# A hybrid decoder layer on eight cores: three gate tiles as the last loads, and rows spread from columns by TensorE

### What does this kernel compute?

```python
mod = jax.nn.silu(c) @ w_ada + b_ada                 # c: one vector of 2048
shift, scale, gate = jnp.split(mod, 3, axis=-1)      # 2048 each
u = x * (1 + scale[:, None, :]) + shift[:, None, :]
h = u @ w_in                                         # widths up to 8704
...
y_pool = _pool_mixer(p_in, w_pool_grp, pool_scale) * jax.nn.silu(p_gate)
y_attn = _sliding_window_attention(q, k, v, sinks) * jax.nn.silu(a_gate)
g_pool, g_attn = jnp.split(jax.nn.sigmoid(g_merge), N_BRANCHES, axis=-1)
merged = g_pool * (y_pool @ w_pool_up) + g_attn * (y_attn @ w_attn_up)
out = merged @ w_out
return _layernorm(DEEPNORM_ALPHA * x + gate[:, None, :] * out, ln_g, ln_b)
```

### What was edited?

Of the 16 gate columns, twelve are loaded among the first 36 tiles of the second phase, one after tile 50, and three behind the last weight tile, the very last of them in four parts. All weight tiles are loaded whole and split, also the last ones. A column becomes a row in one step: TensorE multiplies the column, read 128 times with stride zero as the stationary operand, with the identity. The last output chunk is copied from PSUM by ScalarE and gated, added and summed up in two halves, with the gate row read from PSUM.

```diff
-TAIL_PARTS = (2, 2, 2, 2, 4, 4)
-TAIL = len(TAIL_PARTS)
-WHOLE = (("out", 2, 3), ("out", 3, 3))
+HALF = NB // 2
+LAST_PARTS = 4
+OUT_COLS = (slice(0, NB), slice(NB, 2 * NB), slice(2 * NB, 3 * NB), slice(3 * NB, 3 * NB + HALF),
+            slice(3 * NB + HALF, D))
...
-GATE_AFTER = (2, 5, 8, 10, 13, 15, 17, 19, 21, 23, 25, 27, 30, 33, 36, 39)
+GATE_AFTER = (2, 5, 8, 11, 14, 17, 20, 23, 26, 29, 32, 35, 50)
...
+STREAM += [("mod", _n) for _n in range(2 * NK + len(GATE_AFTER), 3 * NK)]
...
-AT_GATE = (47, 49, 51, 53)
+AT_GATE = (38, 41, 44)
...
-                tail = tile[1] - (NW - TAIL) if tile[0] == "w" else -1
-                if tail < 0:
+                if tile == ("mod", 3 * NK - 1):
+                    for i in range(LAST_PARTS):
+                        sp.dma_start(raw[:, n % RAW, part_cols(i)], source(tile)[:, part_cols(i)]
+                                     ).then_inc(part_landed[i], 16)
+                else:
                     sp.dma_start(raw[:, n % RAW], source(tile)).then_inc(landed[n % RAW], 16)
-                else:
-                    for i, cols in pieces(tile[1]):
-                        sp.dma_start(raw[:, n % RAW, cols], source(tile)[:, cols]
-                                     ).then_inc(part_landed[i], 16)
...
-        @block.gpsimd
-        def _(pool):
-            def repeat(dst, col):
-
-                n = col.shape[1]
-                return nc.gpsimd.tensor_copy(dst.rearrange("p (k n) -> p k n", k=n),
-                                             col.unsqueeze(2).broadcast_to([P, n, P]))
...
+            act.wait_ge(w_used, used("out", 3, 3))
+            nc.scalar.copy(last_out, ps[:, 3]).then_inc(out_copied, 1)
             act.wait_ge(var_made, 1)
...
+            def last_mod_column():
+
+                n = 3 * NK - 1
+                for i in range(LAST_PARTS):
+                    part = raw[:, slot(("mod", n)), part_cols(i)]
+                    dve.wait_ge(part_landed[i], 16)
+                    wait(dve, mod_part, i)
+                    first = bias[:, n:n + 1] if i == 0 else mod_sum[:, i - 1:i]
+                    total = mod[:, n:n + 1] if i == LAST_PARTS - 1 else mod_sum[:, i:i + 1]
+                    nc.vector.tensor_tensor_reduce(out=part, in0=part, in1=c2[:, part_cols(i)], scale=0.5, scalar=first,
+                                                   op0=ALU.mult, op1=ALU.add, accum_out=total
+                                                   ).then_inc(mod_made if i == LAST_PARTS - 1 else mod_part, 1)
...
             def gated(n):
 
-                dve.wait_ge(w_used, used("out", n, 3))
-                dve.wait_ge(row_copied, n + 1)
+                cols = OUT_COLS[n]
+                width = cols.stop - cols.start
                 wait(dve, z_made, n)
-                nc.vector.tensor_tensor(m_attn, ps[:, n], gate_row[:, n * NB:(n + 1) * NB], ALU.mult
-                                        ).then_inc(zg_made, 1)
+                if n < 3:
+                    dve.wait_ge(w_used, used("out", n, 3))
+                    dve.wait_ge(row_copied, n + 1)
+                    product, row = ps[:, n], gate_row[:, cols]
+                else:
+                    dve.wait_ge(out_copied, 1)
+                    dve.wait_ge(row_done, n + 1)
+                    product, row = last_out[:, (n - 3) * HALF:(n - 2) * HALF], ps[:, 10 - n, 0:HALF]
+                nc.vector.tensor_tensor(m_attn[:, 0:width], product, row, ALU.mult).then_inc(zg_made, 1)
...
+            for n in range(2 * NK + len(GATE_AFTER), 3 * NK - 1):
+                mod_column(n)
             statistics(1)
             statistics(2)
-            gated(3)
-            residual(3)
-            statistics(3)
+            last_mod_column()
+            for n in (3, 4):
+                gated(n)
+                residual(n)
+                statistics(n)
...
+            def spread(bank, at, column):
+
+                return nc.tensor.matmul(ps[:, bank, at * P:(at + 1) * P], column.broadcast_to([P, P]), ident[:],
+                                        start=True, stop=True)
...
             def spread_gate(n):
 
-                pe.wait_ge(spread_made, n + 1)
+                pe.wait_ge(mod_made, 2 * NK + 4 * n + 4)
                 pe.wait_ge(ya_made, 2)
                 wait(pe, row_copied, n - 1)
                 for j in range(4):
-                    ins = turn(6 + n % 2, j, spread[:, (4 * n + j) * P:(4 * n + j + 1) * P])
+                    c = 2 * NK + 4 * n + j
+                    ins = spread(6 + n % 2, j, mod[:, c:c + 1])
+                ins.then_inc(row_done, 1)
+
+            def spread_last_gate(half):
+
+                pe.wait_ge(mod_made, 3 * NK - 2 + 2 * half)
+                pe.wait_ge(row_copied, 2 + half)
+                for j in range(2):
+                    c = 3 * NK - 4 + 2 * half + j
+                    ins = spread(7 - half, j, mod[:, c:c + 1])
                 ins.then_inc(row_done, 1)
...
-                if WEIGHTS[m] in WHOLE:
-                    pe.wait_ge(m_raw_made, 1)
-                    for i, cols in pieces(m):
-                        pe.wait_ge(part_landed[i], 16)
-                        for kk in range(cols.start // NB, cols.stop // NB):
-                            ins = nc.tensor.matmul(ps[:, bank], m_raw[:, kk * P:(kk + 1) * P],
-                                                   raw[:, slot(("w", m)), kk * NB:(kk + 1) * NB], start=False,
-                                                   stop=last and kk == KT - 1)
-                    ins.then_inc(w_used, 1)
-                    continue
```

More of the change, by code:

```diff
@@ L140, in hybrid_layer @@
         small = sb("small", [P, 4, NH])
-        stats = sb("stats", [P, 4, 6])
+        stats = sb("stats", [P, D // HALF, 6])
         ln_c = sb("ln_c", [P, 8])
+        mod_sum = sb("mod_sum", [P, LAST_PARTS])
         arena = sb("arena", [P, 10752])
@@ L177, in hybrid_layer @@
         m_attn = arena[:, 7168:7680]
[L178 to L183, removed]
+        last_out = arena[:, 7680:8192]
         ps = ctx.enter_context(nc.psum_tensor("ps", [P, 8, NB], F32))
@@ L188, in hybrid_layer @@
         cols_landed = sem("cols_landed")
-        pscale_rep_made = sem("pscale_rep_made")
-        spread_made = sem("spread_made")
         x_landed = [sem(f"x_landed{n}") for n in range(4)]
@@ L194, in hybrid_layer @@
         wg_landed = sem("wg_landed")
-        part_landed = [sem(f"part_landed{n}") for n in range(sum(TAIL_PARTS))]
+        part_landed = [sem(f"part_landed{n}") for n in range(LAST_PARTS)]
         ident_landed = sem("ident_landed")
-        c_rep_made = sem("c_rep_made")
         c_spread = sem("c_spread")
@@ L205, in hybrid_layer @@
         ln_copied = sem("ln_copied")
-        ln_rep_made = sem("ln_rep_made")
         c_tanh = sem("c_tanh")
@@ L209, in hybrid_layer @@
         bias_made = sem("bias_made")
+        mod_part = sem("mod_part")
         mod_made = sem("mod_made")
@@ L246, in hybrid_layer @@
         m_hi = sem("m_hi")
-        m_raw_made = sem("m_raw_made")
         m_lo = sem("m_lo")
@@ L250, in hybrid_layer @@
         row_copied = sem("row_copied")
+        out_copied = sem("out_copied")
         zg_made = sem("zg_made")
@@ L278, in ln_bank, with part_cols @@
         def ln_bank(n):
-            return 2 + n % 4
+            return (6 + n) % 8
+        def part_cols(n):
+            return slice(n * TILE // LAST_PARTS, (n + 1) * TILE // LAST_PARTS)
         def used(*tile):
             return INDEX[tile] + 1
[L286 to L292, removed]
-            if WEIGHTS[m] in WHOLE:
[L295 to L299, removed]
         block = ctx.enter_context(nc.Block())
@@ L363, in split_w @@
             def split_w(m):
[L365 to L369, removed]
+                wait_landed(act, ("w", m))
                 if m - HI >= N1:
                     act.wait_ge(w_used, m - HI + 1)
[L372 to L376, removed]
+                nc.scalar.copy(hi[:, m % HI], raw[:, slot(("w", m))]).then_inc(w_hi, 1)
             act.wait_ge(cols_landed, 16)
@@ L385, in _ @@
                 act.wait_ge(pscale_spread, n + 1)
-                nc.scalar.copy(pscale[:, n * NB:(n + 1) * NB], ps[:, n]).then_inc(pscale_made, 1)
+                nc.scalar.copy(pscale[:, n * NB:(n + 1) * NB], ps[:, 4 + n]).then_inc(pscale_made, 1)
             for n in range(8):
@@ L463, in split_m @@
                 act.wait_ge(w_used, used("in", 12, QUARTERS - 1))
-                if n == 3:
-                    nc.scalar.mul(m_raw, ps[:, 4 + n % 2], 0.5).then_inc(m_raw_made, 1)
                 nc.scalar.mul(m_t[:, 0, 4 * n:4 * n + 4].rearrange("p c t -> p (c t)"), ps[:, 4 + n % 2], 0.5
@@ L488, in _ @@
                 steps.setdefault(UP0 + 4 * n + 8, []).append(lambda n=n: split_m(n))
-                steps.setdefault(min(AT_GATE[n] + 2, NW - N1 - 1), []).append(lambda n=n: gate_to_row(n))
+            for n in range(3):
+                steps.setdefault(AT_GATE[n] + 2, []).append(lambda n=n: gate_to_row(n))
```

(68 more changed lines are left out.)

### What did one profiled run look like?

How to read it: one execution, slowest core, us unless ns; L and a number is a source line. 1 busy time by engine, 2 the same in 40 slices (tenths; PEclk the granted TensorE clock), 3 DMA queues, 4 the chain that set the end, 5 groups by cost and what they waited for, 6 DMA issues and landing times.

```text
span 505.8 us, 4078 instructions; the slowest of 8 cores (500.5 to 505.8 us)
## 1 busy us (share of the span) xinstructions
PE 399.4 (79%) x1564; PEld 262.5 (52%) x1564; DVE 336.7 (67%) x324; ACT 188.7 (37%) x197; POOL 8.4 (2%) x11
## 2 busy tenths in 40 slices
PE   2578876696778588877799878997778999998990
PEld 2433322232223233655567666875656878676760
DVE  2445266444625641975999888788867789987966
ACT  2500000000000003563675653545646677666520
POOL 3000000000000000000000000020000000000000
PEclk9878988898889879899799998999897999999997
DMA  7999999999999999999999999999999999999912
GB/s 207 305 328 334 339 342 334 343 334 332 336 341 333 321 342 338 339 336 336 340 329 342 329 341 343 336 334 327 341 321 339 341 343 336 337 339 309 299 39 83
DMA packets 24642, 160.19 MB, mean 317 GB/s; under 512 B 2992, under 2 KB 3120, under 8 KB 6320
## 3 DMA queue, kind: packets, MB, share of 16 engines
q1 hardware_dynamic: 23760, 157.42, 92.7%
q10 hardware_dynamic: 864, 2.53, 2.0%
HBM read 158.89 MB, written 1.05 MB: 316 GB/s over the span
## 4 chain that ended last, share of the span: by engine, by line
DMA 57%; PE 29%; DVE 8%; ACT 3%; SPq 1%; issue 1%; DVEq 0%
DMA raw<-w_in 47%; DMA raw<-w_up 7%; PE ps L733 6%; DVE lo L525 5%; PE ps L781 5%; PE ps L735 5%; PE ps L734 5%; DMA raw<-w_out 4%; ACT hi L376 3%; PE ps L793 1%; PE ps L942 1%; PE ps L783 1%; PE ps L786 1%; PE ps L861 1%; DVE arena L575 1%
## 5 line engine op out<-in xcount | busy, mean ns | idle before, releaser
L525 DVE TENSOR_TENSOR lo<-raw,hi 128x2048 fp32r<-128x2048 f32 (+2 forms) x80 | 170.1, 2134 | 57.5 <-ACT hi L376 57.3
L376 ACT CAST hi<-raw 128x2048 fp32r<-128x2048 f32 (+2 forms) x80 | 141.9, 1780 | 120.6 <-DMA raw<-w_in 86.2
L516 DVE CUSTOM_DVE_ANT_0 raw<-raw,c,columns_sb 128x2048 f32<-128x2048 f32 x48 | 112.8, 2350 | 91.4 <-DMA raw<-w_mod 91.3
L733 PE MATMUL ps<-hi,u_own 128*128 128x512 f32 x232 | 99.4, 428 | 35.1 <-DVE lo L525 35.0
L781 PE MATMUL ps<-raw,x_in 128*128 128x512 f32 x128 | 79.5, 779 | 47.5 <-DMA raw<-w_in 36.5
L734 PE MATMUL ps<-lo,u_own 128*128 128x512 f32 x232 | 94.6, 408 | 0.0
L735 PE MATMUL ps<-hi,u_own 128*128 128x512 f32 x232 | 94.4, 407 | 0.0
L781 PEld LDWEIGHTS ps<-raw,x_in 128*128 128x128 f32 x128 | 30.6, 251 | 90.6 <-DMA raw<-w_in 55.1
L733 PEld LDWEIGHTS ps<-hi,u_own 128*128 128x128 f32 x232 | 46.2, 199 | 56.1 <-DVE lo L525 27.6
L398 ACT CAST u_own<-x_in 128x128 fp32r<-128x128 f32 x16 | 4.8, 298 | 136.6 <-DVE x_in L542 136.6
L735 PEld LDWEIGHTS ps<-hi,u_own 128*128 128x128 f32 x232 | 46.0, 198 | 10.5
(11 more groups left out here) (90 smaller groups left out, 214.0 us busy)
## 6 DMA issues: line engine op xcount, KB each, us to landing
raw<-w_in SPq DMA_DIRECT2D x68, 1024.0 KB, 18.4
raw<-w_mod SPq DMA_DIRECT2D x48, 1024.0 KB, 20.1
raw<-w_up SPq DMA_DIRECT2D x16, 1024.0 KB, 17.5
raw<-w_out SPq DMA_DIRECT2D x10, 1024.0 KB, 17.7
raw<-w_out SPq DMA_DIRECT2D x8, 512.0 KB, 16.3
x_in<-xt ACTq DMA_DIRECT2D x4, 512.0 KB, 10.8
raw<-w_out SPq DMA_DIRECT2D x8, 256.0 KB, 14.0
arena<-w_grp SPq DMA_DIRECT2D x1, 1024.0 KB, 16.9
```

The source lines that it names most:

```text
L376: nc.scalar.copy(hi[:, m % HI, cols], raw[:, s, cols]).then_inc(w_hi, 1)
L516: nc.vector.tensor_tensor_reduce(out=tile, in0=tile, in1=c2[:], scale=0.5, scalar=bias[:, n:n + 1], op0=ALU.mult, op1=ALU.add, accum_out=m ...
L525: nc.vector.tensor_tensor(lo[:, s, cols], raw[:, s, cols], hi[:, m % HI, cols].bitcast(F32), ALU.subtract).then_inc(w_lo, 1)
L733: nc.tensor.matmul(ps[:, bank], a_hi, w_hi_part, start=first, stop=False)
```

### What were the times without the change?

| what | before |
|---|---|
| time, median of 3 runs | 513.69 us (507.23 to 515.8) |
| profiled execution: its own time / span of the slowest core | 507.54 us / 505.8 us |
| spans of the eight cores | 500.5 to 505.8 us |
| TensorE busy | 399.4 us (79%) |
| VectorE busy | 336.7 us (67%) |
| ScalarE busy | 188.7 us (37%) |
| GpSimd busy | 8.4 us (2%) |
| read from memory | 158.89 MB, 316 GB/s over the span |
| share of the chain that ended last | DMA 57%, TensorE 29%, VectorE 8% |

### Faster or slower?

Run time stayed within half a per cent, down by 0.49%.

| what | before | after |
|---|---|---|
| time, median of 17 runs each | 508.79 us (506.90 to 517.88) | 505.79 us (504.58 to 507.60) |
| ratio after / before | | 0.9951, 95% interval 0.9932 to 0.9970 |
| profiled execution: own time / span of the slowest core | 507.54 / 505.8 us | 504.58 / 502.8 us |
| TensorE's last weight product ends, mean of the eight cores | 490.75 us | 481.90 us |
| VectorE's aggregation starts, mean of the eight cores | 493.11 us | 490.99 us |

The change makes the kernel faster by half a per cent, about 2.5 us by the ratio. The ratio leaves out disturbed executions, of which the kernel before had several, so it is nearer to 1 than the two medians are. The three executions of before that were known ahead are among the 17; their median, 513.69, lies above that of the 17, 508.79.

The account below looks back on a forecast made before the run. Loads were taken to bound the kernel nearly everywhere, with VectorE setting the new end: 492.7 against 496.18 gains 3.5 us, thin loads perhaps one more. So 4.5 us off 513.69 gives 509 us, range 502 to 514.5.

Parts of the forecast that it names:

- Weight tiles three tiles, 9.4 us, earlier, TensorE following into idle time: Weight stream from about the 27th tile: weight tiles land 9.4 us earlier; 17 us of TensorE idle time can absorb that.
- End of TensorE at 482.5, last split done near 479.5: Tail: TensorE ends near 484.4, or 482.5 if the last two tiles take 2.7 us each; last split some 3 us earlier.
- The rest of the change as a small gain: Whole kernel with gate tiles at their old places: all but the load order gains little, ratio to before 0.9985.
- The work put behind the last split, to 490: VectorE's tail: two columns at 2.35 us each, products and statistics about 3, last column in parts about 2.8; gives 490.
- VectorE and not the load sets the end: At the end: VectorE's 490 us is later than the loads' 484 plus the last part (0.7), so VectorE decides.
- Two half rounds of 2.6 us: Just before the aggregation: two half-width rounds of three operations take about 2.6 us, giving 492.7 against 496.18.
- One more microsecond from the thin loads: Loads at 455 to 480 us, running at 263 to 300 GB/s: perhaps one more us of gain.
- Rows made by TensorE alone give nothing at the start: At the start: no gain from rows made by TensorE alone, since the first column starts when its tile lands.
- The base: The kernel before's median of 513.69 us, from which 4.5 us were taken to give 509 us.

### Why was the prediction right?

The forecast was a small gain within 2%: 4.5 us, 509 us, range 502 to 514.5. Measured were 505.79 us and a gain of half a per cent, 2.5 us by the ratio (3.0 by the medians). Direction and range held; the gain was put some 2 us too high, and one figure on the way, 490 us for the end of VectorE's added work, held only because errors cancelled.

Main cause of the outcome: three gate tiles moved behind the weights let TensorE finish 8.85 us earlier (mean end of its last product 490.75 to 481.90 us), but their columns are VectorE work that stands behind the last split, and VectorE then runs 12.25 us on all eight cores, with no pause above 0.15 us, before it can aggregate. Two more such operations put there raised the stretch to 16.79 us and the ratio to before from 0.9959 to 1.0071; leaving two out lowered it to 0.9895 (on another chip). With the gate tiles put back to their old places, the last one in a single load, the kernel was slower than before, 1.0034 (1.0008 to 1.0059). The same kernel with three late gate tiles, also in single loads, had 0.9950 on that chip: the order is what gained, 4.2 us, and the rest of the change lost part of it.

Point by point:

- Weight tiles three tiles, 9.4 us, earlier, TensorE following into idle time. Right. On the slowest core the last weight tile landed at 476.67 us instead of 485.87 and TensorE's last product ended at 484.0 instead of 493.8; TensorE took up the work between 300 and 400 us (93.86 us busy instead of 84.38), and not in the hundred before, which the forecast had read for it (84.21 instead of 82.81).
- End of TensorE at 482.5, last split done near 479.5. Late by 1.5 and 1.4 us: 484.0 and 480.9. This step failed. The forecast took 9.4 us off TensorE's old end and then 1.8 more, because twelve short products would replace eight slow ones (3.59 us) in each of the last two chunks. That holds while TensorE's own work sets its end, as it did before: it ran without idle time from 467.35 to 493.87 us, and the last tile, landed at 485.87, waited for it until 490.24. In after the landing sets it: landed at 476.67, then 1.9 us of ScalarE, 2.3 of VectorE, and 3.0 of TensorE, whose weight loads had waited 0.51 us for the split; 7.3 to 7.5 us in all on each core. Of the 1.8 us only the last tile's 3.0 instead of 3.59 could count.
- The rest of the change as a small gain. Failed too: with the old order and all else changed, the kernel was slower than before (1.0034). Part of that is the copy of the last products and the two half rounds, 1.2 us between TensorE's end and the aggregation (3.54 against 2.36). The rest of the loss stays open. On the same chip TensorE ended 7.7 to 8.4 us behind the last landing with split tiles and 3.7 to 7.1 with before's tail (6.4 to 8.0 in the trace of before itself), which points at the split of the last tiles; but these are one execution each, and no kernel changed the split, the whole loads or the halves alone.
- The work put behind the last split, to 490. The last part's result was there at 490.08, but that is luck. The start was 1.4 us later than forecast, the last column in four parts took 3.37 us instead of 2.8, the two whole columns 4.54 instead of 4.9; and the products and statistics put off, taken at 3 us, were four statistics of 1.32 us in all, as the products of the third chunk had been dealt with before the last split. The errors cancel.
- VectorE and not the load sets the end. Right: on every core the last part had landed before VectorE took up the first (484.15 against 486.71 on the slowest), and one load instead of four parts made the stretch 1.1 us shorter (12.25 to 11.14), where a load at the end would have made it longer. But the load is near: with two columns left out only some 3 of 4.5 us came back (across chips), and VectorE waited 1.04 us for a gate tile.
- Two half rounds of 2.6 us. They took 3.02; the aggregation started at 493.10 against 492.7 forecast.
- One more microsecond from the thin loads, read as 263 to 300 GB/s (the slices of before go from 209 to 421 there). The rate did rise, to 337 GB/s from 455 to 470 us against 310, but no gain of it is left to see: the last landing moved by 9.2 us on the slowest core, not by more than the 9.4 of three tiles, and the kernel with whole tiles in the old order was no faster than before. Without the term the sum was 3.5 us, against 3.1 between the two profiled aggregations.
- Rows made by TensorE alone give nothing at the start. Right: the kernel before with that part alone gave 1.0002 (0.9975 to 1.0029).
- The base. 4.5 us were taken off 513.69, a median of three runs; over 17 runs before is at 508.79. The sum was nearer than the 509 shows, and the range held partly because it was wide enough for that.

The Trainium skill, page "VectorE: DVE Perf Modes", section on the TRN2 errata, gives (N+151)/0.96 ns for a float32 tensor_tensor of N elements, 2.291 us for 2048; the splits of after (VectorE's subtractions of 2048 elements) take 2.290 us in the mean, so the trace agrees. The same section says that one large tile pays the fixed latency once and many small ones pay it each time. This case agrees and goes further: the four operations of the last column are busy 2.98 us together where one takes 2.34, and with the pauses between them the column took 3.37 us, against 2.26 to the next start.

### What carries over to other kernels?

When a load is moved behind the last one that matters, follow its consumer too: here loads and TensorE gained 9 us, and 12.25 us of serial VectorE work behind the last split gave 6.7 of them back. Before a tail is made cheaper for an engine, look whether that engine is behind the loads there or waits for them: shorter products bring its end forward in the first case and, but for those of the last tile, not in the second. Here a stretch with the same length on all cores (12.24 or 12.25 us) and no idle time in its rows was an engine's; with a wait in it, it went from 8.35 to 8.89 us from core to core. Cutting the last load into parts pays only where the consumer waits for it; where the consumer is late, the parts only add cost, 1.1 us here.

### What did the runs show of the hardware?

A four-part multiply-and-sum whose parts hand on their sum takes 3.37 us where one operation takes 2.26: the parts start 0.90 us apart for 0.75 us operations. In the kernel each waits for the one before, whose read of the accumulator ends 0.15 us before the next part starts; a whole column, which waits for no sum, starts together with that read (483.12 us for both). The float32 product with a stride-zero column as the stationary operand takes twice as many TensorE instructions as a transpose of the same block. Timeline of before, then of after, at the start:

```profile
9.23 8.80 PE L738 MATMUL ps<-ident,arena 128*128 128x128 f32 x56 [9.23 <-DVE arena L504]
```

```profile
7.71 5.75 PE L719 MATMUL ps<-ident,c_act 128*128 128x128 f32 x32 [7.71 <-DVE c_act L456]
13.30 9.10 PE L719 MATMUL ps<-ident,columns_sb 128*128 128x128 f32 x80
23.12 0.63 PE L714 MATMUL ps<-ident,x_in 128*128 128x128 f32 x4 [0.72 <-issue]
```

56 blocks by transpose take 56 instructions and 8.80 us; by product, 16 blocks take 32 instructions and 5.75 us and the other 40 take 80 and 9.10 us, all at a granted clock of 1.00. The first transpose of x starts at 23.12 us instead of 19.18, and the first weight product at 25.48 instead of 24.77; both weight products start at the landing of their tile, and the kernel before with this part alone was no slower (1.0002), so the time doesn't show it.
